# Differential attention on one Trainium2 chip: scores of two key tiles on four banks, and one projection bank

### What is the reference?

```python
D_MODEL, SEQ, N_HEADS, QK_DIM, V_DIM = 1024, 2048, 8, 64, 128

def causal_diff_attention(q1, q2, k1, k2, v, lam):
    # (softmax(q1 k1^T) - lam * softmax(q2 k2^T)) v, causal, scale QK_DIM ** -0.5
    ...

def diff_attn_layer(u, k1, k2, v, w_q, lam_params, subln_g, w_o, lambda_init, cos, sin):
    q = (u @ w_q).reshape(bsz, seq_len, N_HEADS, 2, QK_DIM)
    q1, q2 = rope(q[..., 0, :]), rope(q[..., 1, :])
    lam = exp(sum(lp[0] * lp[1])) - exp(sum(lp[2] * lp[3])) + lambda_init
    o = causal_diff_attention(q1, q2, k1, k2, v, lam)
    o = rmsnorm(o, subln_g) * (1.0 - lambda_init)        # per-head norm
    return o.reshape(bsz, seq_len, N_HEADS * V_DIM) @ w_o

# k1, k2 (with rope) and v: rmsnorm(h) @ w_kv, h being the output of layer 0
```

### Which lines change?

- Steps go in pairs. The scores of steps i+2 and i+3 are emitted before the products of steps i and i+1; the two maps of a step lie on neighbouring banks, 0 and 1 or 2 and 3, and one exponential reads both. The probabilities have four buffers instead of three.
- The outputs of a block move to banks 4 to 6. Projections, output projections and transposes share bank 7.
- A V unit is two key tiles on one bank (sixteen matmuls of 256 columns, one drain). From the second pair of heads on VectorE drains it instead of ScalarE.
- The projections of all pairs are one stream, K, V, Q, V for each block of 512 tokens, taken in a slot after each pair of steps. A slot's size comes from a table, and it never goes past the end of a unit. A slot that holds a transpose holds no projection. There is no flush between pairs of heads.

```diff
--- before.py
+++ after.py
@@ -440,17 +440,13 @@
         self.n += 1
         return self.banks[self.n % len(self.banks)]
 
-    def emit(self, budget):
-        self.credit = min(self.credit, 8.0) + budget
+    def emit(self, budget, last=False):
+        self.credit = min(self.credit, 16.0) + budget
         while self.credit > 0:
             if self.now is None:
-                for u in self.between:
-                    yield "turn", u, self.bank()
-                    if u[0] == 7:
-                        self.units += [("O", u[1], mo) for mo in range(4)]
-                        self.units += [("N", u[1] - 1)] if u[1] else []
-                        self.units += [("O", u[1], mo) for mo in range(4, KD)]
-                self.between = []
+                if last:
+                    for st in self.turns():
+                        yield st
                 while self.units and self.units[0][0] == "end":
                     yield ("free",) + self.units.pop(0)[1:]
                 if not self.units:
@@ -466,12 +462,30 @@
             yield "mm", unit, k, bank
             self.credit -= 0.5 if unit[0] == "V" else 1.0
             self.now[2] += 1
-            if self.now[2] == KD:
+            if self.now[2] == (2 * KD if unit[0] == "V" else KD):
                 yield "done", unit, bank
                 self.now = None
 
+    def slot(self, budget):
+        self.credit = 0.0
+        left = 8
+        if self.now:
+            unit, _, k = self.now
+            left = 8 - (k // 2 if unit[0] == "V" else k)
+        for st in self.emit(min(budget, left)):
+            yield st
+
+    def turns(self, most=99):
+        for u in self.between[:most]:
+            yield "turn", u, self.bank()
+            if u[0] == 7:
+                self.units += [("O", u[1], mo) for mo in range(4)]
+                self.units += [("N", u[1] - 1)] if u[1] else []
+                self.units += [("O", u[1], mo) for mo in range(4, KD)]
+        self.between = self.between[most:]
+
     def flush(self):
-        for st in self.emit(1e9):
+        for st in self.emit(1e9, True):
             yield st
         self.credit = 0.0
 
@@ -500,85 +514,87 @@
     yield ("rope",)
     for kind in ("V", "K", "Q"):
         yield "w", kind, 0
-    f = Filler(proj_units(0, [("V", range(11))])[:-1], [0, 1, 2, 3])
+    f = Filler(proj_units(0, [("V", range(6))])[:-1], [0, 1, 2, 3])
     side = late_norm(4, 3) + n2(4, 3)
     for st in laid(f.flush(), side[:6] + [("lambda",)] + side[6:], ("done",), 2):
...
     units = []
     for tb in range(NTB):
-        units += [("K", 0, tb, 0), ("K", 0, tb, 1)] + ([("V", 0, 11 + tb // 2)] if tb % 2 else [])
+        units += [("K", 0, tb, 0), ("K", 0, tb, 1)] + ([("V", 0, 6)] if tb == 2 else [])
     units.append(("end", "K", 0))
     for tb in range(NTB):
-        units += [("Q", 0, tb, 0), ("Q", 0, tb, 1)] + ([("V", 0, 13 + tb)] if tb < 3 else [])
+        units += [("Q", 0, tb, 0), ("Q", 0, tb, 1)] + ([("V", 0, 7)] if tb == 1 else [])
     units += [("end", "V", 0), ("end", "Q", 0)]
     f = Filler(units, [0, 1, 2, 3])
...
-V_AFTER = {"K": (0, 2, 3, 3), "Q": (2, 2, 2, 2)}
-
-
 def next_units(p):
-
     out = []
-    t = 0
-    for kind in "KQ":
-        for tb in range(NTB):
-            out += [(kind, p, tb, 0), (kind, p, tb, 1)]
-            for _ in range(V_AFTER[kind][tb]):
-                out.append(("V", p, t))
-                t += 1
-        out.append(("end", kind, p))
+    for tb in range(NTB):
+        out += [("K", p, tb, 0), ("K", p, tb, 1)]
+        if tb == NTB - 1:
+            out.append(("end", "K", p))
+        out.append(("V", p, 2 * tb))
+        out += [("Q", p, tb, 0), ("Q", p, tb, 1)]
+        if tb == NTB - 1:
+            out.append(("end", "Q", p))
+        out.append(("V", p, 2 * tb + 1))
     out.append(("end", "V", p))
     return out
 
 
-OFFS = {'diff': 1, 'diff2': 1, 'sumsq': 2, 'root': 6, 'scale': 6, 'turn': 7}
-FILL = [(8.3, 1.95, 3.2), (7.5, 1.7, 1.5), (8.55, 1.2, 3.2), (4.0, 1.5, 1.5)]
+OFFS = {'diff': 1, 'diff2': 1, 'sumsq': 2, 'root': 5, 'scale': 5, 'turn': 8}
+PORTIONS = {2: (8, 8), 4: (4, 5, 3, 8), 6: (5, 4, 8, 8, 0, 8), 8: (8, 8, 5, 8, 8, 3, 8, 8)}
+LAST_PORTIONS = {2: (5, 8), 4: (4, 4, 4, 5), 6: (4, 8, 4, 8, 4, 8), 8: (8, 4, 8, 8, 0, 5, 4, 5)}
 
 
 def attn_order():
     yield ("ones1",)
     todo = []
-    f = Filler([], [6, 7])
+    f = Filler(next_units(1) + next_units(2) + next_units(3), [7])
     n = len(ASTEPS)
     yield "s", 0
-    for i in range(n):
+    yield "s", 1
+    for i in range(0, n, 2):
         p, hd, qb, kt = ASTEPS[i]
-        if i == 0 or ASTEPS[i - 1][0] != p:
-            if p + 1 < 4:
-                f.units += next_units(p + 1) if p + 1 < 3 else proj_units(3, [("K", range(NTB)), ("Q", range(NTB)), ("V", range(16))])
-            else:
-                for tb in range(NTB):
-                    yield "reload", tb
-        if i + 1 < n:
-            if ASTEPS[i + 1][0] != p:
-                for st in SUMS.after(f.flush()):
-                    yield st
-            yield "s", i + 1
-        for st in SUMS.after(f.emit(FILL[p][0 if kt == 0 else 2 if kt == 4 * qb + 3 else 1])):
-            yield st
-            if st == ("free", "Q", 3):
-                todo.append((i + 6, ("wo",)))
-            if st[0] == "rt":
-                todo += [(i + 3, step) for step in n2(5, st[2])]
-        if p == 3 and (hd, qb, kt) == (0, 2, 0):
+        if p == 3 and (i == 0 or ASTEPS[i - 1][0] != p):
+            for tb in range(NTB):
+                yield "reload", tb
+        if i + 2 < n:
+            yield "s", i + 2
+            yield "s", i + 3
+        if p == 3 and (hd, qb, kt) == (0, 3, 0):
             for m in FGROUPS[0]:
                 yield "win", 3, m
             for m in FGROUPS[0]:
                 yield "wout", 3, m
         yield "pv", i
-        for due, st in [t for t in todo if t[0] <= i]:
+        border = kt + 1 == 4 * qb + 3
+        if border:
+            h = 2 * p + hd
+            yield "copy", (h, qb)
+            todo += [(i + 1 + d, (name, (h, qb))) for name, d in OFFS.items()]
+        portion = (PORTIONS if p < 3 else LAST_PORTIONS)[2 * qb + 2][kt // 2]
+        due = [st for at, st in todo if at <= i + 1]
+        todo = [t for t in todo if t[0] > i + 1]
+        if f.between and f.now is None and not border:
+            for st in f.turns(1):
+                yield st
+        else:
+            for st in SUMS.after(f.slot(portion)):
+                yield st
+                if st == ("free", "Q", 3):
+                    todo.append((i + 3, ("wo",)))
+                if st[0] == "rt":
+                    todo += [(i + 4, step) for step in n2(5, st[2])]
+        for st in due:
             if st[0] == "turn":
                 f.between.append(st[1])
             else:
                 yield st
-        todo = [t for t in todo if t[0] > i]
-        if kt == 4 * qb + 3:
-            h = 2 * p + hd
-            yield "copy", (h, qb)
-            todo += [(i + d, (name, (h, qb))) for name, d in OFFS.items()]
+    f.banks = [7, 0, 1, 2, 3]
     rest = [st for due, st in todo]
     held, f.between = f.between, []
...
-KQ = [(kind, p, tb) for p in range(4) for kind in "KQ" for tb in range(NTB)]
+KQ = [(kind, 0, tb) for kind in "KQ" for tb in range(NTB)] + [(kind, p, tb) for p in range(1, 4) for tb in range(NTB) for kind in "KQ"]
...
-        PT = [view(R2, 57472 + i * 2048, BF16, (2, NB)) for i in range(3)]
+        PT = [view(R2, o, BF16, (2, NB)) for o in (57472, 59520, 61568, 71808)]
...
-        PTR = {b: view(PSUM, b * 2048, BF16, (4, 128)) for b in (6, 7)}
+        PTR = {b: view(PSUM, b * 2048, BF16, (4, 128)) for b in (0, 1, 2, 3, 7)}
...
                             else:
-                                q.wait_ge(normed, (3, unit[2] // 4 if kind == "V" else unit[2], "kv_norm", KD - 1))
-                            fill(bank, v_sb if kind == "V" else turned, unit)
+                                q.wait_ge(normed, (3, unit[2] // 2 if kind == "V" else unit[2], "kv_norm", KD - 1))
+                            fill(bank, (v_dv if unit[1] else v_sb) if kind == "V" else turned, unit)
                     if kind == "V":
-                        t = unit[2]
-                        ins = matmul(PS(bank, 0, 256), XC[:, kc, t * 128:(t + 1) * 128], WP["V"][:, kc, :], kc == 0, kc == KD - 1)
+                        two, kv = divmod(kc, KD)
+                        t = 2 * unit[2] + two
+                        ins = matmul(PS(bank, 256 * two, 256 * two + 256), XC[:, kv, t * 128:(t + 1) * 128], WP["V"][:, kv, :],
+                                     kc == 0, kc == 2 * KD - 1, True)
                     elif kind == "O":
...
-                    if kc == KD - 1:
+                    if kc == (2 * KD - 1 if kind == "V" else KD - 1):
...
                     for mp in range(2):
                         a = 64 * mp
-                        fill((2 * i + mp) % 3, probs, (i, mp))
```

(90 more changed lines are left out.)

### Where does the old version spend its time?

One profiled execution on the slowest core, in us unless ns is written; L12 is line 12 of the kernel. 1 busy time (PEld: TensorE's weight loads), 2 busy tenths in 40 slices (PEclk: granted clock), 3 DMA queues, 4 the chain that ended last, 5 costly groups with the idle time before them and its releaser, 6 DMA issues.

```text
span 2767.1 us, 34390 instructions; the slowest of 8 cores (2758.3 to 2767.1 us)
## 1 busy us (share of the span) xinstructions
PE 2629.2 (95%) x13868; PEld 1239.8 (45%) x13868; DVE 1335.6 (48%) x2268; ACT 1004.3 (36%) x1876; POOL 335.7 (12%) x661
## 2 busy tenths in 40 slices
PE   7999999778899999999999999899999999999997
PEld 2444444333334444444444444355545544444443
DVE  2423434677754324447342346565565544343356
ACT  4211014588941110142101115277877862101124
POOL 0000000154310000000000000322222200000000
PEclk9999999989999999999999999999999999999999
DMA  6331252200213311403223123411113502122203
GB/s 170 50 57 16 38 80 43 31 1 1 31 16 58 50 31 32 69 1 47 42 35 54 25 52 104 102 28 34 24 35 77 138 1 43 30 40 48 39 8 122
DMA packets 63071, 131.51 MB, mean 48 GB/s; under 512 B 7616, under 2 KB 19264, under 8 KB 62784
## 3 DMA queue, kind: packets, MB, share of 16 engines
q0 software_dynamic: 32272, 84.95, 19.8%
q1 hardware_dynamic: 30640, 44.37, 5.0%
HBM read 189.05 MB, written 16.78 MB: 74 GB/s over the span
## 4 chain that ended last, share of the span: by engine, by line
PE 80%; ACT 8%; DVE 6%; issue 2%; POOL 1%; DMA 1%; SPq 1%; DVEq 0%; ACTq 0%; POOLq 0%
PE ps L848 80%; ACT R L1011 6%; DVE R L1180 3%; ACT L1011 2%; DVE R L1183 2%; SPq L1568 1%; DVE R L1176 1%; DMA R<-R 1%; DMA R<-xT 0%; POOL R L1522 0%; POOL EC L1463 0%; DVE EC L1391 0%; POOL R L1492 0%; PE ps L1002 0%; ACT ps L1011 0%
## 5 line engine op out<-in xcount | busy, mean ns | idle before, releaser
L848 PE MATMUL ps<-R 128*128 128x512 bf16 (+4 forms) x13472 | 2570.8, 351 | 96.2 <-DVE R L1180 46.8
L848 PEld LDWEIGHTS ps<-R 128*128 128x128 bf16 (+1 forms) x13472 | 1205.2, 98 | 1435.0 <-issue 99.4
L1011 ACT ACTIVATE R<-ps 128x512 bf16<-128x512 f32 (+6 forms) x1149 | 569.9, 542 | 1591.7 <-PE ps L848 1585.8
L1183 DVE TENSOR_TENSOR R<-R,ps 128x512 bf16<-128x512 f32 x352 | 241.8, 687 | 913.1 <-ACT R L1011 912.2
L1180 DVE SCALAR_TENSOR_TENSOR R<-ps,R 128x512 f32<-128x512 f32 (+1 forms) x680 | 460.6, 684 | 179.2 <-PE ps L848 162.7
L1011 ACT ACTIVATE R<-R 128x512 bf16<-128x512 f32 (+2 forms) x357 | 203.2, 612 | 106.3 <-DVE R L1180 86.0
L1180 DVE SCALAR_TENSOR_TENSOR R<-R,EC 128x512 bf16<-128x512 f32 (+3 forms) x392 | 219.6, 619 | 33.4 <-ACT R L1011 32.3
L1424 POOL DMA_DIRECT2D R<-ffn_w_in x88 | 47.1, 537 | 1368.9 <-PE ps L848 1332.8
L1183 DVE TENSOR_TENSOR R<-ps,R 128x512 f32<-128x512 f32 x160 | 103.7, 684 | 114.5 <-PE ps L848 114.2
L1522 POOL TENSOR_TENSOR R<-R,EC 128x128 bf16<-128x128 bf16 x256 | 105.6, 429 | 326.7 <-ACT R L1011 323.5
L1180 DVE SCALAR_TENSOR_TENSOR R<-ps,EC,R 128x511 f32<-128x511 f32 (+3 forms) x128 | 94.1, 746 | 52.3 <-PE ps L848 37.0
(11 more groups left out here) (35 smaller groups left out, 209.4 us busy)
## 6 DMA issues: line engine op xcount, KB each, us to landing
R<-ffn_w_in POOLq DMA_DIRECT2D x88, 512.0 KB, 6.3
R<-ffn_w_out POOLq DMA_DIRECT2D x88, 256.0 KB, 10.6
h_spill<-R SPq DMA_DIRECT2D x4, 2048.0 KB, 11.7
R<-R SPq DMA_DIRECT2D x256, 32.0 KB, 1.9
R<-h_spill SPq DMA_DIRECT2D x4, 2048.0 KB, 19.9
R<-xT SPq DMA_DIRECT2D x3, 2048.0 KB, 11.2
outT<-R SPq DMA_DIRECT2D x6, 1024.0 KB, 4.1
R<-rg_w_in POOLq DMA_DIRECT2D x2, 2048.0 KB, 27.2
```

Source lines behind the costliest of these rows:

```text
L848: return q.go(e.matmul(out, lhsT, rhs, start=first, stop=final, skip_group_check=shared))
L1011: return q.go(e.activation(out, in_, func, bias=bias, scale=scale))
L1183: return q.go(e.tensor_tensor(out, in0, in1, op))
```

### How fast was the old version?

| | |
|---|---|
| time, median of 3 runs | 2766.44 us (2765.51 to 2768.38) |
| profiled execution, its own time | 2768.61 us |
| its span on the slowest core | 2767.1 us |
| PE busy | 2629.2 us (95%) |
| DVE busy | 1335.6 us (48%) |
| ACT busy | 1004.3 us (36%) |
| POOL busy | 335.7 us (12%) |
| granted TensorE clock, mean of the core | 0.982 |

### What did the forecast say?

The prediction took TensorE to set the pace in attention, with only 42 us of idle time and lost clock to be had. Gains of 9 + 6 + 5 = 20 us led to 2746 us, range 2720 to 2773 us.

### Did it help?

Faster: a run takes 0.52% less time than it did.

The kernel takes 2753.47 us (2751.66 at its fastest), and its ratio to the kernel before is 0.9948 with a 95% interval of 0.9925 to 0.997. That is about 14 us faster: clear, and small beside what the change rebuilt.

What follows compares the result with a forecast made beforehand.

Steps and rivals of the forecast that it cites:

- The bound: Three attention stretches on TensorE: matmuls stay, so only 30.3 us idle and about 12 us of clock can be gained.
- 9 us of waits for ScalarE: Attention stage: ScalarE answers sooner and scores stand two steps ahead, returning 9 of TensorE's 10.8 us of waits.
- V copies can move to VectorE at no cost: Attention stage: some 15 us of V copies go to VectorE, busy only 257 of 450 us, off the path.
- 6 us from the even spread of projections: Attention stage: projections spread evenly over a pair, not flushed before the next pair, return about 6 us.
- 5 us of clock: Attention stage: a steadier TensorE regains about 5 us of its lowered granted clock.
- The strongest way to the other side: Single projection bank: units and transposes wait half a microsecond each for VectorE, 50 us, near 2790 us; slower 0.20.
- the three terms that were added up: Attention stage gains: 9 us ScalarE waits, 6 us projection spread, 5 us clock, together 20 us.

### Why was the prediction right in its range and wrong in its steps?

The main cause of the gain is TensorE's own: with the scores of two steps together it changes between matmuls of 64 rows and of 128 rows 317 times instead of 637 times. With the scores split again and all else kept, the changes were 635, TensorE's idle time the same, and the attention stage (from its first score matmul to its last product) took 483.9 us instead of 459.2 us. That is 24.7 us (20.6 us where ScalarE copied V), more than the whole gain of the stage, 16.6 us. In the traces the start of a matmul after such a change comes about 98 ns later than its predecessor's columns ask for; 320 changes at 98 ns are 31 us. All of it is in the starts: those changes that fell at full clock and at no wait took 58.9 us beyond the columns with the scores split and 27.2 us with them together. Part was given back, since between the scores of two neighbouring steps, which now follow one another, 12.5 us passed beyond the columns, waits included, instead of 1.7 us.

The parts add up so. With the scores split and the V copies back on ScalarE, the stage took 466.5 us, 9.3 us less than the 475.8 us of before. The scores of two steps together took 20.6 us off that, to 445.9 us, and V copies on VectorE gave 13.3 us back, to 459.2 us.

- Forecast: 20 us, 2746 us. Measured: ratio 0.9948, about 14 us, 2753.5 us. The direction and the range (2720 to 2773 us) held.
- The bound was "the matmuls stay, so only TensorE's 42 us of idle time and lost clock are to be had". This step failed. The count and the columns stayed, but busy time in the stage fell by 24 us. The profile counts the time lost at a change as busy (the record of a product lasts 220 ns, longer than the 153 ns to the next start), so no row of waits shows it; the starts of the matmuls before the change did, 153 ns apart where a product's own time is 57 ns, and 319 ns where 512 columns take 216 ns.
- Forecast: 9 us of waits for ScalarE come back. The wait rows show 10.8 us falling to 6.8 us, 4 us. With two exponentials a step again, the stage took 461.0 us against 459.2 us, so the single exponential was worth 2 us in time, and at most some 10 us, since that kernel also had 15.8 us less at half clock. A larger part of ScalarE's old hold on TensorE stood in hardly any row of waits: before the change the second score matmul of a step, whose bank ScalarE was still reading, started late in 70 of 320 steps, 11.7 us in sum; after it, in none. It stays away when the scores are split and when there are two exponentials, so it belongs to the four banks and the one signal a step, not to the order or the single instruction. Which of these two it is was not tried.
- Forecast: V copies can move to VectorE at no cost, since it was busy only 257 of 450 us, 57% of the time. This failed, and it is where the gain was given back. With the V copies on ScalarE again, the stage took 445.9 us instead of 459.2 us, and with the scores split as well 466.5 us instead of 483.9 us: 13 to 17 us. VectorE also drains the K and Q projections and works through the epilogue of a block in order, and TensorE waits on its bank for that queue. With the V copies on ScalarE its idle time was 39.8 us instead of 47.6 us; on one core the direct waits for a V copy are 7.5 us of that, and the waits for the output copy behind it 2.1 us. The stage also ran at half clock for 30.7 us instead of 44.4 us, which can be up to 6.9 us; that this follows from the shorter waits is argued, not shown.
- Forecast: 6 us from the even spread of projections. The old waits at transposes did go: from the starts of transposes to those of the next matmuls 25.1 us passed before and 10.3 us after. But the waits for the copy of a block's outputs rose from 3.9 to 14.7 us, and total idle time in the stage from 38.1 to 47.6 us. With both the order of the scores and the V copies undone, what is left of the change made the stage 9.3 us shorter than before. What can be named of this is the 11.7 us of late second scores and 4.7 us less idle time (33.4 against 38.1 us), less what 39.3 instead of 27.3 us at half clock cost, up to 6.0 us: some 10 us together. How much of the 4.7 us comes from the even spread was not tried by itself.
- Forecast: 5 us of clock come back. The contrary happened: 27.3 us of the stage at half clock became 44.4 us, a loss of up to 8.5 us. The step that failed is that TensorE would be steadier: its new waits for the output copy stand right ahead of stretches at half clock, as shown below.
- The strongest way to the other side was the single projection bank at half a microsecond a unit, 50 us. Of that 5.1 us (waits for the sums over the bank) and 5.4 us (waits for a V copy) showed.

So it was luck that the time came out near the forecast. A gain of 21 to 25 us was not seen, a loss of 13 to 17 us was not believed, and of the three terms that were added up, the one for the clock had the wrong sign.

The output copy is the wait that shows VectorE's queue best. VectorE around one of them in the changed kernel (core 3; TensorE resumes at 1896.67 after 1.89 us):

```profile
1892.57 0.87 DVE L1188 TENSOR_SCALAR R<-R,EC 128x128 f32<-128x128 f32 x4
1893.47 1.14 DVE L1192 SCALAR_TENSOR_TENSOR R<-R,EC 128x128 f32<-128x128 f32 x4
1894.64 0.69 DVE L1195 TENSOR_TENSOR R<-R 128x512 f32<-128x512 f32 x1
1895.37 0.69 DVE L1414 TENSOR_REDUCE EC<-R 128x4 f32<-128x512 f32 x1
1895.97 0.55 DVE L1384 COPY R<-ps 128x387 f32<-128x387 f32 x1
```

The copy is the last of five groups without a gap: after a short block the epilogue of the block before stands ahead of it. Putting the two instructions of the sum of squares behind the copy left the stage at 459.8 us, since the next user of the queue then waited.

Such a wait also costs clock. TensorE ahead of a wait of the same kind on the same core, in it, just behind it and a little later (columns: stretch, length, busy us and count of TensorE's matmuls, its weight loads, VectorE, ScalarE, GpSimd, then granted clock, DMA share and GB/s):

```profile
1831.00:1836.80 5.80, 5.31 (x33) 1.95 (x30) 4.83 (x15) 2.21 (x4) 2.11 (x4) 1.00 0.14 37
1836.80:1838.70 1.90, 0.04 (x1) 0.07 (x2) 1.87 (x4) 1.90 (x4) 0.00 (x0) 1.00 0.13 35
1838.70:1840.00 1.30, 1.26 (x19) 1.07 (x20) 1.30 (x4) 0.84 (x3) 0.00 (x0) 1.00 0.00 0
1840.50:1843.00 2.50, 2.50 (x17) 1.26 (x15) 2.40 (x12) 1.04 (x2) 0.00 (x0) 0.50 0.00 0
```

TensorE stood idle for 1.9 us, went on at full clock, and from 1840.1 us on ran at half clock (1.2 instead of 2.4 GHz). Over the eight cores this followed 32 of 42 waits of 1.8 to 1.95 us for VectorE, and 15 of 41 with the V copies on ScalarE; what tells these apart is open.

### What carries over to other kernels?

Before taking TensorE's busy time as fixed, look at the time from one matmul's start to the next by kind, and count how often the rows in use change: here a change cost 92 to 103 ns between starts and 65 to 78 ns of the kernel's time each (20.6 to 24.7 us over 318), and putting two tiles' scores together halved their number. An engine that is busy 57% of the time is not free to take work: where it also frees the banks that TensorE waits for, in order, 16 us of copies (24 at 0.69 us) cost 13 to 17 us. A wait of 1.9 us that keeps coming back can cost clock besides its own length. When several parts come in one change, undo them one at a time and two at a time; the best kernel measured here keeps the pairing and leaves V with ScalarE, at 2743 us.

### What was not expected of the hardware?

- Matmuls on the two halves of the rows start 3 to 4 ns apart and run side by side, and a late second one is nearly invisible in the waits, because TensorE counts as busy: 11.7 us over 320 steps, of which 1.9 us stand in rows of waits.
- ScalarE's exponential over 1024 columns on two banks took 1024 ns, against 600 ns for 512; but splitting all 320 of them again added only 20 us of busy time, since neighbours overlap (starts mostly 477 ns apart, durations of 605 ns).
- The granted clock fell to half for 44.4 us of the stage instead of 27.3 us, although TensorE's share of busy time in the stage, 90%, was close to the 92% of before. With two exponentials a step it was 28.6 us at a share of 88%. Single waits of 1.9 us stand ahead of many of the drops, but not every such wait is followed by one.
